# Score products and streams' outputs of an HGRN layer as quarters of 32 stationary columns

## The chip, the cores and the metric

The kernel runs on one core of a Trainium2 chip. The metric is the device time of one execution in microseconds, the median of several runs. The program computes one inference step of a small streaming audio encoder in one launch.

## The reference, cut to what matters

The trunk has two layers, each a token mixer followed by a convolutional feed-forward part. The mixer of the second layer is HGRN2, a gated linear recurrence; it is the only part that the change touches. There are 1024 frames of one new stream and 16 frames of each of 8 running streams: 1152 frames, 9 chunks of 128 (the last chunk holds the running streams). There are 8 heads of 128 key and 128 value channels. For each head and block of 16 frames:

```
bcum = cumsum(log_f)
decay = where(mask, exp(minimum(bcum[t] - bcum[s], 0)), 0)
scores = einsum('bhtk,bhsk,bhtsk->bhts', qc, kc, decay)
o = scores @ ic + (qc * exp(bcum)) @ s
s = exp(b_last) * s + (kc * exp(b_last - bcum)).T @ ic
```

All matrices are fp32, and the result has to be about that exact.

## The kernel before, in words

Tensors lie with features on the 128 partitions and the 1152 frames along the free dimension. The kernel doesn't use the reference's blocks of 16. For a head it builds the scores of a whole 128x128 chunk by levels of a binary tree: level 0 is the diagonal, and level l joins neighbouring groups of 2^(l-1) frames, keys from the first and queries from the second. Between levels DVE multiplies keys and queries in place by the decay of a group (`raised`, L3241 and L3243). After each product DVE copies from PSUM, under a mask of that level, what belongs to it into `SC` (`pick`, L3221; `picks`, L3311). What the mask leaves out is computed and never read.

Products of levels 0 and 1 are one fp32 matmul of 128 stationary key columns and 128 moving query columns for each of 9 chunks (`scores`, L1649). Levels 2 to 7 are done two at a time (`joined`, L1661; J2, J4 and J6 below). There DVE and ScalarE (ACT) lay out the queries in six planes, 192 columns a chunk (`widened`, L3269 and L3275), and one matmul of 128 stationary and 192 moving columns a chunk gives both levels. A joined product has a part A (chunks 0 to 4) and a part B (4 chunks for J2, 3 for J4 and J6). J4's part B has one more plain product for the streams' chunk (L1665). A part of a product, or an L0 or L1, is called a block here.

The output of a head (`outputs`) is values times `SC` (L1716), plus the carried state times the queries for chunks 1 to 7 (L1718). For the last chunk it adds 8 small products, one for each running stream: its 128x128 state `SIN` stationary and its 16 query columns moving (L1722).

Between these blocks PE runs the layer's large projections, which are the bulk of its work: `part` (L1605), with F, Q, V and G of 1024x128 weights for each head. Operands are split into high and low fp32r halves, XH, XL, WH and WL, and a row is three matmuls of 384 moving columns with one stationary tile. The order of parts and blocks is written by hand: in a middle head G(0-2), sums of the head before (L1735), G(2-3), L0, G(3-5), L1, G(5-8), J2A, V(0-1), J2B, V(1-3), value transposes (L1676), V(3-6), J4A, V(6-8), J4B, F(0-6), J6A, F(6-8), J6B, Q(0-3), key transposes (L1688), Q(3-5), state steps (L1706) and the streams' states (L1698, two halves of 64 rows), Q(5-8), outputs. Heads 6 and 7 have other orders.

A projection starts when DVE has read the one before it out of its three banks (`projected`, L3191, 384 columns an instruction; `a_bank` and `a_free` tell PE). A block waits for DVE's last step on its keys and queries (`kq`, `q_wide`) and for its PSUM banks (`s_free`, two places). After each block one semaphore, `s_full`, goes up with its last matmul. Reciprocals of the head before (`inverse`, L3335) and the gate (L3342) run on DVE between these steps. An fp32 matmul leaves two records in the trace, one for each pass, each with a weight load (PEld).

The kernel has one other place with column-tiled matmuls: the depthwise convolution of the first layer, `convolved` (L1422), with 64 stationary columns at a time going to PSUM partitions 0 to 63 and 64 to 127 in turn, and 40 moving columns.

Of the kernel before, what the change touches and what calls it, by code (L numbers as in the profile page):

```python
# [12 lines left out]
P = 128  # L13
D = 1024
SEQ = 1024
NB, NS = 8, 16
T = SEQ + NB * NS
# [8 lines left out]
BLK = 32  # L26
# [14 lines left out]
PCH = SEQ // P  # L41
# [66 lines left out]
JOINED = (2, 4, 6)  # L108
A_CHUNKS = 5
WIDE = 6 * P // 4  # L110
# [62 lines left out]
def small_place(what):  # L173
    return 1 if what in NARROW else 0
# [36 lines left out]
def build(nc, d_w, d_x, d_par, d_taps, d_ffp, d_fhist, d_chist, d_state, d_const, d_mask,  # L211
          o_y, o_convp, o_convs, o_hgp, o_hgs, o_ffn):
    with ExitStack() as ctx:
# [64 lines left out]
        def cut(*shape, of=None):  # L278
            n = 1
            for s in shape:  # L280
                n *= s
            v = HGA[:, at[0]:at[0] + n]
            at[0] += n
            assert at[0] <= ARENA_F, at[0]
            if len(shape) == 2:
                v = v.rearrange("p (a b) -> p a b", a=shape[0])
            return v
# [51 lines left out]
        QFS = [cut(T, of=HGA) for _ in range(2)]  # L339
        KRS = [cut(T, of=HGA) for _ in range(2)]  # L340
# [9 lines left out]
        SIN = cut(NB, P, of=HGA)  # L350
# [234 lines left out]
        def small(what):  # L585

            p = small_place(what)
            return FLAT[:, SMALL_AT[p]:SMALL_AT[p] + (SEQ if p else T)]
# [10 lines left out]
        def chunk(what, c):  # L599
            return small(what)[:, c * P:(c + 1) * P]  # L600

        def part_chunks(l, part):


            if part == "A":
                return 0, A_CHUNKS
            return A_CHUNKS, TCH if l < JOINED[1] else PCH

        def wide(h, part):


            if part == "A":
                return X[:, KD - 1, 0:A_CHUNKS * WIDE]
            home = X[:, KD - 2, :] if h < HEADS - 1 else QFS[h % 2 ^ 1]
            return home[:, 0:(TCH - A_CHUNKS) * WIDE]

        def joined_out(l, part, i, n=1):

            at = SMALL_AT[small_place(f"J{l}{part}")] + 2 * P * i
            return FLAT[:, at:at + 2 * P * n]  # L620
# [111 lines left out]
        def emptied_small(eng, what, h):  # L732

            eng.wait_ge(s_free[small_place(what)], small_rank(what, h) + 1)
# [5 lines left out]
        def emptied_big(eng, what, h):  # L740

            eng.wait_ge(a_free, big_no(what, h) + 1)
# [483 lines left out]
        def _(pe):  # L1226
# [331 lines left out]
            def ln_row(j, c, k):  # L1558

                s = (U_PW2 + j) % 2  # L1560
                pe.wait_ge(ln_lo, KD * c + k + 1)
                wh, wl = WH[:, s, k * P:(k + 1) * P], WL[:, s, k * P:(k + 1) * P]
                for q, (w, x) in enumerate(((wh, XH), (wh, XL), (wl, XH))):
                    ins = nc.tensor.matmul(ps_bank(T_PW2 + j, c), w, x[:, k, third(c)],  # L1564
                                           start=(k == 0 and q == 0), stop=(k == KD - 1 and q == 2),
                                           skip_group_check=True)
                return ins
# [5 lines left out]
            for j in range(2):  # L1573
                for k in range(KD):
                    ins = ln_row(j, NCH - 1, k)
# [52 lines left out]
            def take(what, h):  # L1628

                n = small_rank(what, h)  # L1630
                if n:
                    pe.wait_ge(s_free[small_place(what)], n)
                elif small_place(what):
                    pe.wait_ge(mb_free, M_HG + 3)
                else:
                    emptied_big(pe, "Q", 0)

            def scores(l, h):

                if l == 0:  # L1640
                    emptied_big(pe, "Q", h)
                elif h == 0:
                    emptied_big(pe, "V", h)
                pe.wait_ge(kq, h * (LEVELS + 1) + l + 1)
                what = f"L{l}"
                take(what, h)
                for c in range(TCH):
                    a = slice(c * P, (c + 1) * P)
                    ins = nc.tensor.matmul(chunk(what, c), KRS[h % 2][:, a], QFS[h % 2][:, a], start=True, stop=True)  # L1649
                ins.then_inc(s_full, 1)  # L1650

            def joined(l, part, h):

                n = 2 * JOINED.index(l) + (part == "B")
                pe.wait_ge(kq, h * (LEVELS + 1) + 3 + n)
                pe.wait_ge(q_wide, 2 * len(JOINED) * h + n + 1)
                take(f"J{l}{part}", h)
                c0, c1 = part_chunks(l, part)
                for c in range(c0, c1):
                    q = wide(h, part)[:, (c - c0) * WIDE:(c - c0 + 1) * WIDE]  # L1660
                    ins = nc.tensor.matmul(joined_out(l, part, c - c0)[:, 0:WIDE], KRS[h % 2][:, c * P:(c + 1) * P], q,  # L1661
                                           start=True, stop=True)
                if (l, part) == (JOINED[1], "B"):
                    a = slice(PCH * P, T)
                    ins = nc.tensor.matmul(joined_out(l, part, PCH - c0)[:, 0:P], KRS[h % 2][:, a], QFS[h % 2][:, a],  # L1665
                                           start=True, stop=True)
                ins.then_inc(s_full, 1)

            def values(h):
# [39 lines left out]
            def outputs(h):  # L1709

                emptied_small(pe, "DS", h)
                pe.wait_ge(state_in, 16 * (h + 1))
                take("O", h)
                q = QFS[h % 2]
                for c in range(TCH):
                    nc.tensor.matmul(chunk("O", c), VT[:, c, :], SC[:, c, :], start=True, stop=c in (0, PCH))  # L1716
                    if 0 < c < PCH:
                        nc.tensor.matmul(chunk("O", c), ST[:, c - 1, :], q[:, c * P:(c + 1) * P],  # L1718
                                         start=False, stop=True)
                for b in range(NB):  # L1720
                    a = PCH * P + b * NS
                    ins = nc.tensor.matmul(chunk("O", PCH)[:, b * NS:(b + 1) * NS], SIN[:, b, :],  # L1722
                                           q[:, a:a + NS], start=False, stop=True, skip_group_check=True)
                ins.then_inc(s_full, 1)

            def sums(h):
# [14 lines left out]
            part("Q", 0, 5, KD)  # L1741
            first_values()
            scores(0, 0)
            part("G", 0, 0, 4)
            scores(1, 0)
            part("G", 0, 4, KD)
            for h in range(HEADS - 2):
                if h:
                    part("G", h, 0, 2)
                    sums(h - 1)  # L1750
                    part("G", h, 2, 3)
                    scores(0, h)
                    part("G", h, 3, 5)
                    scores(1, h)
                    part("G", h, 5, KD)
                joined(2, "A", h)
                part("V", h + 1, 0, 1)
                joined(2, "B", h)
                part("V", h + 1, 1, 3)
                values(h)  # L1760
                part("V", h + 1, 3, 6)
                joined(4, "A", h)
                part("V", h + 1, 6, KD)
                joined(4, "B", h)
                part("F", h + 1, 0, 6)
                joined(6, "A", h)
                part("F", h + 1, 6, KD)
                joined(6, "B", h)
                part("Q", h + 1, 0, 3)
                keys(h)  # L1770
                part("Q", h + 1, 3, 5)
                state_steps(h)
                stream_states(h)
                part("Q", h + 1, 5, KD)
                outputs(h)

            h = HEADS - 2
# [24 lines left out]
            stream_states(h)  # L1802
            part("Q", h + 1, 5, KD)
            outputs(h)

            h = HEADS - 1
# [47 lines left out]
            stream_states(h)  # L1854
            first_out(4, 6, lows=False)
            outputs(h)
            first_out(0, 1, highs=False)
            sums(h)
# [1795 lines left out]
```

## Time and profile before

| | |
|---|---|
| time, median of 3 runs | 2660.12 us (2658.79 to 2665.41) |
| the profiled execution's own time | 2661.12 us |
| its span, first to last instruction | 2659.3 us |
| mean granted TensorE clock | 0.996 of full |
| PE busy | 2612.0 us |
| DVE busy | 2185.4 us |

PE is TensorE's matmuls, PEld its weight loads, DVE is VectorE, ACT is ScalarE, POOL is GpSimd. Busy time is the union of an engine's records. The HGRN layer with its projections runs from 1161.6 to about 1790 us. Matmul records overlap each other, since they are pipelined and their ends are modelled; their starts tell more than their durations. Releasers are inferred from semaphores.

### The profile page before, as it was taken

What the parts mean: (1) busy time and instruction counts of PE and PEld (TensorE: products, weight loads), DVE (VectorE), ACT (ScalarE), POOL (GpSimd) and SP (SyncE); (2) the same over time, 40 slices, a digit from 0 to 9 for tenths busy, and PEclk for the clock granted to TensorE, in tenths of its full rate; (3) what the DMA queues carried; (4) which work ended last, traced back from release to release, by engine and by line L of the source; (5) the groups of instructions that cost most, each with busy time, mean ns of one, the idle gap of its engine ahead of it and who ended that gap; (6) DMA issues with size and microseconds to landing.
All of it is one profiled execution on the core that took longest, in us unless ns stands there. A gap on an engine that the chain in (4) does not pass through costs nothing.

```text
span 2659.3 us, 46160 instructions
## 1 busy us (share of the span) xinstructions
PE 2612.0 (98%) x18796; PEld 2563.5 (96%) x18796; DVE 2185.4 (82%) x2653; ACT 963.5 (36%) x1593; POOL 1494.2 (56%) x1184
## 2 busy tenths in 40 slices
PE   8999999999999999999999999999999999999998
PEld 8999899999999999999999999989999999999998
DVE  8887778999999898776777777896899999989875
ACT  4012635444444334331222122132444444442433
POOL 4224576777777579762111212127577777765995
PEclk9999999999999999999999999999999999999999
DMA  5333252222111523131111111115322221243231
GB/s 161 66 72 57 100 201 103 70 75 74 69 70 72 215 92 119 54 131 33 42 49 41 49 42 49 41 65 189 137 75 75 75 73 69 74 189 111 84 102 72
DMA packets 162402, 235.08 MB, mean 88 GB/s; under 512 B 77584, under 2 KB 112400, under 8 KB 162192
## 3 DMA queue, kind: packets, MB, share of 16 engines
q1 hardware_dynamic: 81680, 158.36, 17.9%
q10 hardware_dynamic: 80512, 73.78, 8.4%
q8 instruction: 149, 2.44, 0.4%
q14 instruction: 61, 0.50, 0.1%
HBM read 172.91 MB, written 59.20 MB: 87 GB/s over the span
## 4 chain that ended last, share of the span: by engine, by line
PE 91%; DVE 6%; issue 1%; ACT 0%; POOL 0%; DMA 0%; DVEq 0%; ACTq 0%; POOLq 0%
PE BANKS L1283 37%; PE BANKS L1377 13%; PE BANKS L1605 13%; PE BANKS L1243 13%; PE BANKS L1879 3%; PE BANKS L1661 2%; PE BANKS L1422 2%; PE BANKS L1649 1%; PE BANKS L1564 1%; DVE XL L2617 1%; PE BANKS L1716 1%; DVE HGA L3241 1%; PE BANKS L1735 1%; DVE XB_B L3083 1%; PE BANKS L1706 1%
## 5 line engine op out<-in xcount | busy, mean ns | idle before, releaser
L1283 PE MATMUL BANKS<-XB_A,OPS 128*128 128x288 f32 x3432 | 511.2, 297 | 0.0
L1283 PEld LDWEIGHTS BANKS<-XB_A,OPS 128*128 128x128 f32 x3432 | 473.4, 189 | 3.6 <-issue 1.0
L1283 PE MATMUL BANKS<-XB_B,OPS 128*128 128x288 f32 x2904 | 437.2, 296 | 0.0
L998 POOL TENSOR_TENSOR SMALL<-WRAW 128x1 f32<-128x1 f32 x76 | 20.4, 268 | 696.5 <-PE BANKS L1605 455.5
L1283 PEld LDWEIGHTS BANKS<-XB_B,OPS 128*128 128x128 f32 x2904 | 404.1, 189 | 0.0
L3032 DVE SCALAR_TENSOR_TENSOR C<-U,HGA,C 128x1168 f32<-128x1168 f32 x176 | 274.1, 1578 | 36.0 <-ACT C L2283 34.5
L1028 POOL TENSOR_TENSOR OPS<-RAW,OPS 128x512 fp32r<-128x512 f32 x126 | 164.3, 1317 | 200.4 <-ACT OPS L2190 200.4
L1028 POOL TENSOR_TENSOR OPS<-TMP,OPS 128x512 fp32r<-128x512 f32 x168 | 223.2, 1339 | 50.9 <-ACT OPS L2190 50.9
L3104 DVE TENSOR_TENSOR X<-BANKS,X 128x576 f32<-128x576 f32 x224 | 167.8, 750 | 68.0 <-PE BANKS L1377 67.8
L2190 ACT ACTIVATE OPS<-TMP 128x512 fp32r<-128x512 f32 x168 | 106.2, 633 | 283.9 <-POOL TMP L1022 180.6
L1001 POOL TENSOR_TENSOR WL<-WRAW,WH 128x1024 fp32r<-128x1024 f32 x76 | 189.3, 2491 | 6.1
L1605 PE MATMUL BANKS<-XH,WH 128*128 128x384 f32 x744 | 186.7, 355 | 0.7 <-issue 0.4
L1605 PE MATMUL BANKS<-XL,WH 128*128 128x384 f32 x744 | 169.5, 335 | 0.0
L1605 PE MATMUL BANKS<-XH,WL 128*128 128x384 f32 x744 | 169.1, 334 | 0.0
L1283 PE MATMUL BANKS<-XB_X,OPS 128*128 128x288 f32 x1056 | 169.0, 295 | 0.0
L1022 POOL TENSOR_TENSOR TMP<-RAW,TMP 128x512 f32<-128x512 f32 x84 | 151.9, 1809 | 9.3
L1022 POOL TENSOR_TENSOR TMP<-RAW 128x512 f32<-128x512 f32 x84 | 155.1, 1846 | 3.3
L1283 PEld LDWEIGHTS BANKS<-XB_X,OPS 128*128 128x128 f32 x1056 | 150.6, 189 | 0.0
L1605 PEld LDWEIGHTS BANKS<-XH,WH 128*128 128x128 f32 x744 | 129.9, 188 | 14.7 <-issue 9.3
L1605 PEld LDWEIGHTS BANKS<-XL,WH 128*128 128x128 f32 x744 | 133.0, 188 | 0.0
L1605 PEld LDWEIGHTS BANKS<-XH,WL 128*128 128x128 f32 x744 | 132.8, 188 | 0.0
L2283 ACT ACTIVATE C<-U,HGA 128x1168 f32<-128x1168 f32 x88 | 119.6, 1359 | 35.3 <-DVE U L3021 35.0
(368 smaller groups left out, 5981.7 us busy)
## 6 DMA issues: line engine op xcount, KB each, us to landing
RAW<-in_w SPq DMA_DIRECT2D x84, 512.0 KB, 4.2
WRAW<-in_w SPq DMA_DIRECT2D x68, 512.0 KB, 3.6
g_kept<-C ACTq DMA_DIRECT2D x44, 512.0 KB, 2.6
x_kept<-X ACTq DMA_DIRECT2D x24, 576.0 KB, 3.0
XB_BF<-x_kept SPq DMA_DIRECT2D x16, 576.0 KB, 7.8
XB_BF<-g_kept SPq DMA_DIRECT2D x32, 288.0 KB, 4.8
WAY_BF<-g_kept SPq DMA_DIRECT2D x32, 288.0 KB, 4.8
WRAW<-in_w SPq DMA_DIRECT2D x32, 256.0 KB, 3.0
```

Source lines behind the costliest of these rows:

```text
L1001: nc.gpsimd.tensor_tensor(WL[:, s, :], WRAW[:, s, :], WH[:, s, :].bitcast(F32), ALU.subtract).then_inc(w_split, 1)
L1022: nc.gpsimd.tensor_tensor(tmp(out), a, b, how).then_inc(op_sum, 1)
L1028: nc.gpsimd.tensor_tensor(op(r)[:, 1], source, op(r)[:, 0].bitcast(F32), ALU.subtract).then_inc(op_lo, 1)
L1243: ins = nc.tensor.matmul(ps_bank(n, c), w, x[:, third(c)], start=(k == 0 and q == 0), stop=(k == last and q == 2), skip_group_check=betwee ...
L1283: ins = nc.tensor.matmul(out[:, cols], w[:, a, p, :], x[:, b, cols], start=s in OPENS and p == 0 and q == 0, stop=p == PAIRS - 1 and q == ...
L1377: ins = nc.tensor.matmul(out[:, cols], w[:, a, p, :], x[:, b, cols], start=s in OPENS and p == 0 and k == 0, stop=p == 1 and k == 2, skip_ ...
L1605: ins = nc.tensor.matmul(big_place(what, h)[:, c, :], w, x[:, k, third(c)], start=(k == 0 and q == 0), stop=(k == KD - 1 and q == 2), skip ...
L1879: ins = nc.tensor.matmul(ps_bank(T_HG + m, c), w, x[:, k, third(c)], start=(k == 0 and q == 0), stop=(k == KD - 1 and q == 2), skip_group_ ...
L2190: A(op(r)[:, 0], source, ACT.Copy).then_inc(op_hi, 1)
L2283: A(C[:, half, :], U[:, half, 2:EXT], ACT.Identity, bias=CB[:, at:at + 1], scale=FFP[:, at, FW2:FW2 + 1]).then_inc(tap_done, 1)
L3032: return V.scalar_tensor_tensor(out=C[:, half, :], in0=U[:, half, k:k + CE], scalar=FFP[:, at, k:k + 1], in1=C[:, half, :], op0=ALU.mult, ...
L3104: V.tensor_tensor(x, way_region(n, s, ab), x, ALU.add).then_inc(read_v, 1)
```

## The change

`scores` and the plain product in J4B become four matmuls a chunk: the 32 key columns of a quarter are stationary, the 32 query columns of the same quarter move, and the result goes to that quarter's 32 PSUM partitions. The masks of these levels keep nothing outside of the four squares on the diagonal. J2 and J4 become four matmuls a chunk, each quarter of the keys with its 48 of the 192 widened columns. J6, whose groups are 32 frames, takes for each key quarter only the planes that are read: planes 3 and 5 and, apart, plane 0 for quarter 0, planes 1 and 4 for quarter 1, and plane 2 for quarter 2; quarter 3 is stationary nowhere. The streams' outputs become four matmuls of 32 stationary state columns each with the same 16 moving columns. The first L0 (head 0), and both parts of the first J2 (head 0), stay whole. The other engines' programs are untouched.

```diff
--- before.py
+++ after.py
@@ -1635,6 +1635,21 @@
                 else:
                     emptied_big(pe, "Q", 0)
 
+            QUARTERS = [slice(a, a + BLK) for a in range(0, P, BLK)]
+
+            LAST_PLANES = ((0, slice(3, 6, 2)), (1, slice(1, 5, 3)), (2, slice(2, 3)), (0, slice(0, 1)))
+
+            def planes(v):
+
+                return v.rearrange("p (f m) -> p f m", f=6)
+
+            def near_scores(out, h, c, quarters=QUARTERS):
+
+                k, q = KRS[h % 2][:, c * P:(c + 1) * P], QFS[h % 2][:, c * P:(c + 1) * P]
+                for own in quarters:
+                    ins = nc.tensor.matmul(out[own, own], k[:, own], q[:, own], start=True, stop=True)
+                return ins
+
             def scores(l, h):
 
                 if l == 0:
@@ -1645,8 +1660,7 @@
                 what = f"L{l}"
                 take(what, h)
                 for c in range(TCH):
-                    a = slice(c * P, (c + 1) * P)
-                    ins = nc.tensor.matmul(chunk(what, c), KRS[h % 2][:, a], QFS[h % 2][:, a], start=True, stop=True)
+                    ins = near_scores(chunk(what, c), h, c, QUARTERS if l or h else (slice(0, P),))
                 ins.then_inc(s_full, 1)
 
             def joined(l, part, h):
@@ -1658,12 +1672,18 @@
                 c0, c1 = part_chunks(l, part)
                 for c in range(c0, c1):
                     q = wide(h, part)[:, (c - c0) * WIDE:(c - c0 + 1) * WIDE]
-                    ins = nc.tensor.matmul(joined_out(l, part, c - c0)[:, 0:WIDE], KRS[h % 2][:, c * P:(c + 1) * P], q,
-                                           start=True, stop=True)
+                    out, k = joined_out(l, part, c - c0)[:, 0:WIDE], KRS[h % 2][:, c * P:(c + 1) * P]
+                    if h == 0 and l == JOINED[0]:
+                        ins = nc.tensor.matmul(out, k, q, start=True, stop=True)
+                    elif l == JOINED[-1]:
+                        for j, of in LAST_PLANES:
+                            own = QUARTERS[j]
+                            ins = nc.tensor.matmul(planes(out)[own, of], k[:, own], planes(q)[:, of], start=True, stop=True)
+                    else:
+                        for own, of in zip(QUARTERS, [slice(a, a + WIDE // 4) for a in range(0, WIDE, WIDE // 4)]):
+                            ins = nc.tensor.matmul(out[own, of], k[:, own], q[:, of], start=True, stop=True)
                 if (l, part) == (JOINED[1], "B"):
-                    a = slice(PCH * P, T)
-                    ins = nc.tensor.matmul(joined_out(l, part, PCH - c0)[:, 0:P], KRS[h % 2][:, a], QFS[h % 2][:, a],
-                                           start=True, stop=True)
+                    ins = near_scores(joined_out(l, part, PCH - c0)[:, 0:P], h, PCH)
                 ins.then_inc(s_full, 1)
 
             def values(h):
@@ -1719,8 +1739,9 @@
                                          start=False, stop=True)
                 for b in range(NB):
                     a = PCH * P + b * NS
-                    ins = nc.tensor.matmul(chunk("O", PCH)[:, b * NS:(b + 1) * NS], SIN[:, b, :],
-                                           q[:, a:a + NS], start=False, stop=True, skip_group_check=True)
+                    for own in QUARTERS:
+                        ins = nc.tensor.matmul(chunk("O", PCH)[own, b * NS:(b + 1) * NS], SIN[:, b, own],
+                                               q[:, a:a + NS], start=False, stop=True, skip_group_check=True)
                 ins.then_inc(s_full, 1)
 
             def sums(h):
```

## Rows read from the trace of the kernel before

**Rows 1.** The page, span and busy time of PE, its loads and DVE

```profile
span 2659.3 us, 46160 instructions
...
PE 2612.0 (98%) x18796; PEld 2563.5 (96%) x18796; DVE 2185.4 (82%) x2653; ACT 963.5 (36%) x1593; POOL 1494.2 (56%) x1184
```

**Rows 2.** Windows: length, busy PE, PEld, DVE, ACT, POOL, granted clock, DMA

```profile
1358.00:1434.00 76.00, 75.81 (x470) 72.83 (x469) 56.27 (x104) 16.20 (x18) 14.21 (x12) 1.00 0.14 43
...
1737.00:1790.00 53.00, 48.87 (x289) 44.06 (x288) 47.99 (x87) 21.91 (x24) 12.43 (x10) 0.97 0.18 60
```

**Rows 3.** Groups by form on PE, records x: busy us, mean ns

```profile
L1661 PE MATMUL BANKS<-X,HGA 128*128 128x192 f32 x380 | 69.3, 327 | 2.1 <-DVE HGA L3221 1.2 <-DVE X L3275 0.6 <-ACT X L2513 0.3
...
L1661 PE MATMUL BANKS<-HGA 128*128 128x192 f32 x20 | 3.8, 330 | 0.4 <-DVE HGA L3311 0.4
```

**Rows 4.** Timeline of PE, head 4: L0, J2A, streams' outputs; start, length

```profile
1433.93 2.17 PE L1649 MATMUL BANKS<-HGA 128*128 128x128 f32 x18
...
1436.47 0.70 PE L1605 MATMUL BANKS<-XL,WH 128*128 128x384 f32 x3
...
1445.81 1.79 PE L1661 MATMUL BANKS<-X,HGA 128*128 128x192 f32 x10
...
1447.96 0.68 PE L1605 MATMUL BANKS<-XL,WH 128*128 128x384 f32 x3
...
1501.70 1.86 PE L1722 MATMUL BANKS<-HGA 128*128 128x16 f32 x16
...
1504.02 0.68 PE L1605 MATMUL BANKS<-XL,WH 128*128 128x384 f32 x3
```

**Rows 5.** Windows, L1422 alone: length, busy PE with records, clock, DMA

```profile
252.00:254.00 2.00, 2.00 (x76) 1.00 0.04 8
252.00:256.00 4.00, 4.00 (x144) 1.00 0.05 8
263.00:264.00 1.00, 1.00 (x22) 0.50 0.81 119
263.00:266.00 3.00, 3.00 (x60) 0.50 0.27 40
```

**Rows 6.** Timeline of PE around one part of the convolution

```profile
85.47 0.69 PE L1243 MATMUL BANKS<-XH,WL 128*128 128x384 f32 x3
86.08 2.53 PE L1422 MATMUL BANKS<-HGA 128*64 128x40 f32 x80
88.54 0.79 PE L1243 MATMUL BANKS<-XH,WH 128*128 128x384 f32 x3
89.17 0.68 PE L1243 MATMUL BANKS<-XL,WH 128*128 128x384 f32 x3
```

**Rows 7.** Timeline of head 4, DVE's steps and PE's loads behind them

```profile
1433.72 2.55 DVE L3335 RECIPROCAL HGA<-HGA 128x384 f32<-128x384 f32 x1 [2.48 <-ACT HGA L2470]
...
1437.42 1.46 DVE L3221 COPY_PREDICATED HGA<-HGA,BANKS 128x1152 f32<-128x1152 uint8 x1
...
1439.00 2.08 PEld L1649 LDWEIGHTS BANKS<-HGA 128*128 128x128 f32 x18
...
1444.07 1.45 DVE L3221 COPY_PREDICATED HGA<-HGA,BANKS 128x1152 f32<-128x1152 uint8 x1
...
1446.02 1.49 DVE L3191 TENSOR_TENSOR HGA<-BANKS,RSTD 128x384 f32<-128x384 f32 x3 [0.50 <-PE BANKS L1605]
...
1465.83 0.19 PEld L1605 LDWEIGHTS BANKS<-XH,WH 128*128 128x128 f32 x1 [0.28 <-DVE HGA L3191]
...
1486.20 0.53 PEld L1688 LDWEIGHTS BANKS<-CONST,HGA 128*128 128x128 f32 x5 [0.47 <-DVE HGA L3243]
```

**Rows 8.** Timeline of PE, head 0: the streams' states by row halves

```profile
1262.54 1.95 PE L1706 MATMUL BANKS<-HGA 128*128 128x128 f32 x16
1264.42 1.13 PE L1698 MATMUL BANKS<-HGA 64*128 64x512 f32 x4
...
1266.12 0.34 PE L1605 MATMUL BANKS<-XL,WH 128*128 128x384 f32 x1
```

## The prediction

> **What bounds the kernel now.** I read the page first: TensorE (PE) is busy 98% of the span and VectorE (DVE) 82% [rows 1]. That alone does not say that an instruction less on PE is time less, so I read the stage of the change next, by stretches. In a middle head of the HGRN layer PE is busy 75.8 of 76.0 us and DVE 56.3; in the last head PE is busy 48.9 of 53.0 and DVE 48.0 [rows 2]. So heads 0 to 6 are PE's, and head 7 is a chain in which DVE has the larger part. Third, the groups by form, to see what the change can touch: the joined products are 400 records (380 + 20), thus 200 fp32 matmuls of two passes each, 25 a head [rows 3]. Last, the timeline, for what one matmul costs when the next one is ready, and for what DVE has finished just before PE wants it.
>
> **What a matmul costs now.** A record's own duration overlaps with its neighbours', so I go by starts. A row of three 384-column products takes 0.52 us from its start to the next row's. From the first record of J2A to the second row behind it are 2.15 us; less one row, 1.63 us for 10 records, 0.163 a pass, **0.325 us a chunk**. The same for L0: 2.54 - 0.52 = 2.02 us for 18, **0.224 a chunk**; and for the streams' 16 in O: 2.32 - 0.52 = 1.80, **0.225 each** [rows 4]. 128 moving columns and 16 cost the same, so there the pass waits for its weight load (128 columns, 0.112 us); at 192 columns it is bound by what streams (0.85 ns a column).
>
> **What a tiled matmul costs.** The nearest rows are the convolution's: 128x64 stationary halves with 40 moving columns. At the full clock a window of 4 us holds 68 passes more than one of 2 us: **29 ns a pass, 58 ns a matmul** [rows 5]. A full width needs 112 a pass, so this is what half a load (56) costs if the two halves of the array work side by side. Is it the array or the issuing that sets the pace? At half the clock 2 us more hold 38 passes instead of 68 [rows 5]: the pace follows the array's clock, so issuing can do at least 29 ns a pass and may do much better. By the array alone a quarter's load takes 28 ns (a quarter of 112) and four quarters run at once: two passes, 2 x 28 / 4 = 14 ns a matmul. So a quarter costs between 14 and 58 ns. The row is tiled two ways and bound by its loads; the new form is tiled four ways, with four times the instructions of the full form for half the array time or less, so neither end is its own. I take the middle, **36 ns**. The Trainium skill, TensorEngine Tiling, Instruction Overhead, gives every matmul an overhead of about 60 cycles and advises against tiling along a dimension that is already small. My estimate from it is 25 ns a pass at 2.4 GHz, 50 a quarter, which would leave 4 us of the gain; the trace allows it, but has nothing closer than 29.
>
> **What a change of tiling costs.** The full row at 85.47 has the array for 0.52 us, and the tiled block starts 0.09 after that; its 80 passes at 29 ns are 2.33 of the 2.46 us to the next row, 0.13 more; that row takes 0.63 instead of 0.52, 0.11 more [rows 6]. Together **0.33 us a block**. The blocks of full width pay none of it now: in [rows 4] the rows around them close up. The change makes tiled 15 blocks of L0 and L1, 14 of J2, 16 of J4, 16 of J6 and 8 of O, 69 in all, nearly all between rows of full width: some 22 us of changes of mode, which the smaller matmuls have to earn first.
>
> **Block by block**, old less new, with 4 x 0.036 = 0.144 a chunk and 0.33 a block. L0 and L1: 2.01 - 1.63 = 0.39 each. J2A (5 chunks): 1.63 - 1.05 = 0.58. J2B (4): 1.30 - 0.91 = 0.39. J4A 0.58. J4B (3 and a near one): 1.20 - 0.91 = 0.29. J6 is different: quarter 0 streams 64 and 32 columns, 96 x 2 passes x 0.85 ns = 0.163 a chunk however cheap the rest; J6A 1.63 - 1.14 = 0.49, J6B (3) 0.98 - 0.82 = 0.16. O's streams: 1.80 - 1.48 = 0.32. That is 3.6 us a head on PE's own account.
>
> **How much of it PE keeps.** PE has the time free but does not everywhere find DVE ready. (a) L1's products go to the banks of L0's, which DVE's pick frees: it ends at 1438.88 (1437.42 + 1.46), and PE loads L1's first weights at 1439.00. Just so J2A waits for the pick of L1, which ends at 1445.52, and begins at 1445.81 [rows 4, 7]. From the reciprocal at 1433.72 to that pick DVE has work without a pause of note. So of the 0.78 that L0 and L1 give, some 0.24 is kept. (b) Behind J2A, J4B and J6B stands the next projection, whose banks DVE frees by reading out the one just done: 1.49 us from 1446.02, thus to 1447.51, with PE's third bank wanted at 1447.65. Of J2A's 0.58, 0.15 is kept. At J4B PE already waits 0.28 us for this; J4B and J6B keep nothing. (c) PE waits 0.47 us for DVE ahead of the key transposes as it is [rows 7]; that chain starts from the end of the F projection, so it moves with it and takes nothing from what stands before. J2B, J4A, J6A and O lie inside projections or well ahead of their readers: 0.39 + 0.58 + 0.49 + 0.32 kept. Sum 2.17 us a head: heads 1 to 5 give 10.9. Head 0 (L0 and J2 unchanged): J4A, J6A and O, 1.4. Head 6 has its joined blocks closer together, and its J4A and J6A come within a microsecond of DVE: I give it 1.2. Head 7: O alone, 0.4. Sum 13.9 us.
>
> What else moves: no DMA and no wait is added, DVE's picks read the same planes, the semaphore still comes from each block's last matmul. PE gets 398 chunks x 6 = 2388 more passes, 13% of its 18796 records; their code loads lie on queues that are nearly idle. I cost these at nothing; if the code came late, it would be seen as PE's "issue" time.
>
> The profiled execution took 2661.12 us (span 2659.3 and 1.8 around it), 1.0 over the median of the three runs. 2661.1 - 13.9 = 2647.2, or by the median 2646.2; I forecast **2647 us**.
>
> **Rivals.**
> *Array pace.* If issuing is never in the way: 14 ns a quarter, 21 where 48 columns stream (48 x 2 x 0.85 / 4). Kept: J2B 0.63, J4A 0.87, J6A 0.49, O 0.97, and 0.39 as above for L0, L1 and J2A, 3.35 a head; 22 us in all with the outer heads, **2639**. For it: down to 29 ns a pass nothing in the trace shows issuing as a limit. Against: it asks for 16 instructions in about 60 ns, for blocks of up to 72 passes.
> *Issue floor.* If PE starts a pass at best a little closer than the 29 ns it now keeps up, say 25, a quarter costs 50. L0, L1 and O then become dearer by 0.12 or 0.13 each, J2B gives 0.17, J4A and J6A 0.30 each, J2A its 0.15: 0.55 a head, some 4 us, **2657**. The trace neither shows nor excludes it. The Trainium skill, TensorE: Matmul & The Clock Gate, Back-to-back issue gap, has such a floor of about 25 ns from start to start.
> *DVE takes the rest.* If DVE's order holds PE at J2B, J4A or J6A too, as in head 7, only O and a little of the others stay, 5 us, **2656**.
> *Slower.* If a quarter is no cheaper than a half, 58 ns, L0, L1 and O lose 0.42 each (23 blocks, 9.6 us), J4B and J6B 0.06, J2A and J4A and J6A win 0.13: 7 us slower, 2668. The row-half block of the streams' states also shows a dearer change of mode: from 1262.54, 16 x 0.112 on, to 1266.12 less 0.52 are 1.27 us, of which four 512-column passes, two at a time, stream 0.87; 0.41 is left [rows 8]. With 0.41 instead of 0.33, 69 blocks add 5 us: **2673**. This rival decides from about 53 ns a quarter on, where the sum is zero.
> That the change does nothing is excluded: 398 chunks are issued otherwise.
>
> **Chances.** Forecast 0.33, array pace 0.22, issue floor 0.18, DVE 0.13, slower 0.14. What a measurement of this kernel can tell from no change is about 0.3%, 8 us (2652 to 2668). Faster 0.55 (the first two), same 0.31, slower 0.14. Range 2637 to 2668: it takes in all but the slower case and the tail below array pace. The likeliest alone: 2642 to 2653.
>
> **What would show it.** In the changed profile: the timeline's starts in J4A and L1 give the price of a quarter (36 ns: J4A's five chunks in about 1.05 us to the next row with the change of mode); weight loads of the first full row behind a block start some 0.13 us after its last matmul; PE's waits for DVE L3191, and for the picks ahead of J2A and L1, grow by what I have called lost; a head in the middle lasts about 73.9 instead of 76.0 us. The prediction is wrong if a quarter costs over 45 ns, or if the waits grow by more than the 1.4 us a head.

## The result, and the profile after

The changed kernel took **2634.72 us** in the median of four runs (2633.32 to 2637.11); the kernel before, beside it, 2659.45 (2658.64 to 2665.41). The ratio is 0.9903, 95% interval 0.9886 to 0.992: faster by 1.0%. The forecast was 2647, its range 2637 to 2668; the time lies 2.3 us below the range. The direction was right, the size not: 13.9 us were forecast; 24.7 came between the medians and 27.8 between the profiled spans. The rival "array pace" (2639) was nearer than the forecast.

The profiled execution took 2633.32 us. Its page, to be read against [rows 1]:

```profile
span 2631.5 us, 50936 instructions
...
PE 2566.3 (98%) x21184; PEld 2496.5 (95%) x21184; DVE 2189.0 (83%) x2653; ACT 963.3 (37%) x1593; POOL 1495.6 (57%) x1184
```

PE has exactly the 2388 passes more that were counted, is 46 us less busy and still 98% busy; the span is 27.8 us shorter. From the start of L0 in head 0 to the end of the HGRN stage (where the products of L1900 start, L1879 before) the trace loses 26.7 us. A middle head lasts from one SUM product (L1756; L1735 before) to the next. Windows of that length, of after and then of before:

```profile
1418.00:1490.37 72.37, 70.06 (x782) 63.93 (x781) 55.78 (x103) 16.21 (x19) 14.21 (x12) 1.00 0.14 47
```
```profile
1429.73:1505.70 75.97, 75.76 (x470) 72.79 (x469) 56.27 (x103) 16.20 (x19) 14.23 (x12) 1.00 0.14 43
```

That is 3.60 us a head, at the full granted clock in both, and PE is now idle for 2.3 us of it where it was idle for 0.2. The idle time has releasers; the waits of PE over the stage in the changed kernel (total us, times, longest):

```profile
PE BANKS L1684 <- DVE HGA L3242: 7.6, 7, 2.1
PE BANKS L1650 <- DVE HGA L3242: 4.7, 6, 0.8
...
PE BANKS L1605 <- DVE HGA L3212: 2.5, 7, 0.8
```

L1684 is the joined quarters of J2 and J4 (L1681 those of J6), L1650 the near ones, L3242 the pick (L3221 before), L3212 the read-out of a projection (L3191 before). Where they stand in the middle head is in its timeline, which answers to [rows 4] and [rows 7] (called head 4 there; with the heads counted from 0, as everywhere else, it is head 3):

```profile
1422.68 0.83 PE L1650 MATMUL BANKS<-HGA 128*32 128x32 f32 x72
1423.44 0.79 PE L1605 MATMUL BANKS<-XH,WH 128*128 128x384 f32 x3
1424.07 0.68 PE L1605 MATMUL BANKS<-XL,WH 128*128 128x384 f32 x3
...
1426.05 1.42 DVE L3242 COPY_PREDICATED HGA<-HGA,BANKS 128x1152 f32<-128x1152 uint8 x1
1427.37 2.53 DVE L3356 RECIPROCAL HGA<-HGA 128x384 f32<-128x384 f32 x1
1427.62 0.82 PE L1650 MATMUL BANKS<-HGA 128*32 128x32 f32 x72 [0.78 <-DVE HGA L3242]
...
1432.65 1.44 DVE L3242 COPY_PREDICATED HGA<-HGA,BANKS 128x1152 f32<-128x1152 uint8 x1
1433.98 1.47 DVE L3212 TENSOR_TENSOR HGA<-BANKS,RSTD 128x384 f32<-128x384 f32 x3
1434.24 0.63 PE L1684 MATMUL BANKS<-X,HGA 128*32 128x48 f32 x40 [0.92 <-DVE HGA L3242]
...
1446.05 0.69 PE L1605 MATMUL BANKS<-XH,WL 128*128 128x384 f32 x3
1446.66 0.63 PE L1684 MATMUL BANKS<-X,HGA 128*32 128x48 f32 x40
1447.23 0.81 PE L1605 MATMUL BANKS<-XH,WH 128*128 128x384 f32 x3
1447.87 0.69 PE L1605 MATMUL BANKS<-XL,WH 128*128 128x384 f32 x3
...
1450.58 0.46 PE L1684 MATMUL BANKS<-X,HGA 128*32 128x48 f32 x24
1450.68 1.49 DVE L3212 TENSOR_TENSOR HGA<-BANKS,RSTD 128x384 f32<-128x384 f32 x3 [2.11 <-PE BANKS L1605]
1450.86 0.24 PE L1650 MATMUL BANKS<-HGA 128*32 128x32 f32 x8
1451.39 1.28 PE L1605 MATMUL BANKS<-XH,WH 128*128 128x384 f32 x3 [0.29 <-DVE HGA L3212]
...
1461.44 1.06 PE L1681 MATMUL BANKS<-X,HGA 128*32 128x64 f32 x40
...
1463.06 0.68 PE L1605 MATMUL BANKS<-XL,WH 128*128 128x384 f32 x3
...
1487.76 0.74 PE L1743 MATMUL BANKS<-HGA 128*32 128x16 f32 x64
...
1489.05 0.68 PE L1605 MATMUL BANKS<-XL,WH 128*128 128x384 f32 x3
```

How to read a block's cost here: a row that follows another closely starts 0.52 us after it. J4A's predecessor starts at 1446.05, so its slot ends at 1446.57; J4A starts at 1446.66, 0.09 later; the second row behind it starts at 1447.87, so the first one's slot began at 1447.35. J4A costs 1447.35 - 1446.57 = **0.78 us**. It cost 1.63. The same reading (from the block's start to the second row, less 0.52, plus the 0.09 to 0.10 ahead of it) gives 0.97 for L0 (2.02 before), 1.19 for J6A (1.63), 0.87 for O (1.80). J2B is 0.68 (1.30). Two blocks begin late: L1 stands 0.78 us and J2A 0.92 us until the pick before them ends. The row behind J4B waits for its banks. PE stands 0.29 us ahead of its first product. The third product, by its single record, starts at 1452.22, just behind the read-out that ends at 1452.17 (1450.68 + 1.49). Before, only that last wait was there, with 0.28 us [rows 7]. It sets the price in both kernels: J4B costs 1.50 us as it did.

L0's 72 passes begin at 1422.68, and by the single records the last one starts 634 ns later: 17.6 ns a quarter. Eight passes (one chunk of four quarters) take 84 ns at the very start, then 63 to 64, once 92, and from there 66 to 67: **8.0 to 8.4 ns a pass**. O's quarters, with 16 moving columns instead of 32, take the same 63 to 67. J4A's, with 48, take 85, which is about what their streaming would take four at a time (8 x 48 x 0.85 / 4 = 82, an estimate from the 0.85 ns a column of the full width).

How the 3.60 us of the middle head come about, as the change of the time between neighbouring marks (starts of blocks) of the two traces:

```
L0 -> L1   -0.23     J2B -> values' transposes  -0.72     J6A -> J6B              -0.43
L1 -> J2A  -0.09     these -> J4A               +0.10     J6B -> key transposes   -0.11
J2A -> J2B -0.48     J4A -> J4B                 -0.84     O -> SUM                -0.92
                     J4B -> J6A                  0.00     SUM -> next L0          +0.10
```

O is taken from its first product (L1736); from the key transposes to it nothing changes. Blocks in quarters start 0.10 us behind their slot, and the segments of 0.10 or 0.11 are that. Head 0 gives 3.24 (forecast 1.4), heads 1 to 5 3.6 each (2.17), head 6 4.42 (1.2), head 7 with what follows it 1.09 (0.4).

### The profile page after: what moved, and what is told of

It reads as the page before. It is cut to its first block and busy times, and to the rows that moved or that the text cites. A ratio compares the mean times of both kernels' runs of the same rounds, so it can differ in the third digit from the quotient of the medians.

```text
span 2631.5 us, 50936 instructions
## 1 busy us (share of the span) xinstructions
PE 2566.3 (98%) x21184; PEld 2496.5 (95%) x21184; DVE 2189.0 (83%) x2653; ACT 963.3 (37%) x1593; POOL 1495.6 (57%) x1184
```

## The experiments

My theory after the result: **the array alone sets the price of a quarter, as its four column groups load and stream side by side (about 8 ns a pass); 0.33 us for a change of tiling holds; what a block saves is lost where DVE's picks or the third bank are late.** Rivals were that the gain comes from the L and J2 blocks after all, that issuing sets the pace, that the change of mode is cheaper or paid once only, and that B parts contribute. "Head" is the time from SUM to SUM of a middle head: 75.97 before, 72.37 after.

**Three parts, each alone.** First only the plain products: L0, L1 and the one in J4B.

```diff
-                    if h == 0 and l == JOINED[0]:
-                        ins = nc.tensor.matmul(out, k, q, start=True, stop=True)
...
+                    ins = nc.tensor.matmul(out, k, q, start=True, stop=True)
...
-                    for own in QUARTERS:
-                        ins = nc.tensor.matmul(chunk("O", PCH)[own, b * NS:(b + 1) * NS], SIN[:, b, own],
-                                               q[:, a:a + NS], start=False, stop=True, skip_group_check=True)
+                    ins = nc.tensor.matmul(chunk("O", PCH)[:, b * NS:(b + 1) * NS], SIN[:, b, :],
+                                           q[:, a:a + NS], start=False, stop=True, skip_group_check=True)
```

> Quarters in L0, L1 and J4's plain product alone; J2, J4, J6 and the streams' products whole. Theory A (DVE's order takes most of what L0 and L1 save): an L0 falls from 2.01 to 0.97 us of PE time, but PE then waits for DVE's picks ahead of L1 and J2A, and a middle head gets only some 0.3 us shorter: 2 to 3 us faster than before. Rival F (every block's saving counts in full): 1.05 us for each of 15 blocks, 16 us faster.

Measured: 2660.35 against 2660.13 us, ratio 0.9995 (0.9986 to 1.0005): nothing. The head lasts 75.82, 0.15 less. L0 costs 0.97 us, 1.05 less than before, and this is what becomes of it:

```profile
1513.46 0.82 PE L1650 MATMUL BANKS<-HGA 128*32 128x32 f32 x72 [0.78 <-DVE HGA L3233]
...
1520.08 1.86 PE L1676 MATMUL BANKS<-X,HGA 128*128 128x192 f32 x10 [0.90 <-DVE HGA L3233]
```

PE arrives early at L1 and waits 0.78 us for the pick of L0 (L3233 here), arrives early again at J2A and waits 0.90 us for the pick of L1. Two blocks that each save one microsecond save a head 0.15. I had allowed 2 to 3 us in all; it is nearer to none.

Then the joined products alone (L0, L1, the plain one of J4B and O whole), and the streams' outputs alone (all scores whole). The edit is shown for L0 and L1; the other blocks are put back to the form of before in the same way:

```diff
-                    ins = near_scores(chunk(what, c), h, c, QUARTERS if l or h else (slice(0, P),))
+                    ins = near_scores(chunk(what, c), h, c, (slice(0, P),))
```

> Quarters in J2, J4 and J6 alone; L0, L1, J4's plain product and the streams' whole. Theory A: J2B 0.62, J4A 0.84 and J6A 0.43 are kept, J2A, J4B and J6B are lost to the next projection's third bank: about 2.0 us a middle head, 13 us in all. Rival F: 3.9 us a head, 29 us.

> Quarters in the streams' outputs alone. Both theories: the 8 products fall from 1.80 to 0.56 us and 0.33 for the change of mode, and nobody else is in the way: 0.9 us a head, 7 us in all.

Measured: joined 2648.84, ratio 0.9956 (0.994 to 0.9973), head -1.98; streams 2654.79, 0.998 (0.9971 to 0.9989), head -0.92. The three parts alone give 0.15 + 1.98 + 0.92 = 3.05 us a head, together 3.60. The 0.55 more is at J2A. Its cost, with the waits on both sides, falls by 0.12 us where L1 is whole (1.63 before, 1.51 here) and by 0.66 where L1 is in quarters (2.77 in the first of these runs, 2.11 with all changed). Without the smaller L1, J2A gives back to the banks most of what its quarters save. With it, PE stands ahead of J2A, and the read-out (L3212 at 1433.98 in after's rows) is under way before J2A starts at 1434.24, so less of it is left to wait for behind.

**What sets the price of a quarter?** The same quarters in another order: all chunks of quarter 0, then of quarter 1, and so on, in L0 and L1. The same 72 passes and loads, but neighbours now want the same columns of the array.

```diff
-                for c in range(TCH):
-                    ins = near_scores(chunk(what, c), h, c, QUARTERS if l or h else (slice(0, P),))
+                for own in QUARTERS if l or h else (slice(0, P),):
+                    for c in range(TCH):
+                        ins = near_scores(chunk(what, c), h, c, (own,))
```

> As the changed kernel, but L0 and L1 go quarter by quarter: all 9 chunks of quarter 0, then all of quarter 1, and so on. The same 72 passes. Theory A (a quarter's passes wait for its weight loads, 32 ns each, and only different quarters run side by side): the 18 passes of one quarter follow each other, some 0.58 us a quarter, 2.3 us and 0.33 a block. Rival I (the pace of 9 ns is the issue of instructions): no change, 0.97 us a block.

```profile
1501.90 2.17 PE L1650 MATMUL BANKS<-HGA 128*32 128x32 f32 x72
1504.00 0.79 PE L1605 MATMUL BANKS<-XH,WH 128*128 128x384 f32 x3
1504.63 0.68 PE L1605 MATMUL BANKS<-XL,WH 128*128 128x384 f32 x3
```

The block costs 1504.63 - 0.52 - 1501.90 + 0.09 = 2.30 us instead of 0.97; the time is 2645.85 us (one run), the head 73.59. By the single records a pass starts 31.7 ns after the one before it in its quarter. At each of the three changes of quarter some passes of both run side by side, which saves about 0.1 us each time; so the last pass starts after 1.97 us, and 0.33 is left for the change of tiling. (2.63 was expected, without that overlap.) So a quarter's pass lasts 32 ns, and 8 ns is that divided by four: **the four column groups work side by side, but only where neighbouring instructions belong to different ones.** Fewer columns alone bring nothing: whole, the block cost 2.02.

Then halves of 64 columns instead of quarters, two side by side (J6 stays; L0, L1 and O take `HALVES` for `QUARTERS` like J2 and J4 here):

```diff
+            HALVES = [slice(a, a + 2 * BLK) for a in range(0, P, 2 * BLK)]
...
-                        for own, of in zip(QUARTERS, [slice(a, a + WIDE // 4) for a in range(0, WIDE, WIDE // 4)]):
+                        for own, of in zip(HALVES, [slice(a, a + WIDE // 2) for a in range(0, WIDE, WIDE // 2)]):
```

> As the changed kernel, but halves of 64 stationary columns in L0, L1, J2, J4 and the streams' outputs (J6 as in the changed kernel). Half as many passes, each with twice the load. Theory A (weight loads, or what streams, set the pace in each column group): 58 ns a half, L0 9 x 0.117 + 0.33 = 1.38 us; J4A 5 x 0.163 + 0.33 = 1.15; the streams 1.26. Rival I (issue sets the pace, 9 ns a pass): L0 0.32 + 0.33 = 0.65 us, J4A 0.5, the streams 0.6.

```profile
1500.55 1.27 PE L1651 MATMUL BANKS<-HGA 128*64 128x64 f32 x36
...
1502.38 0.68 PE L1605 MATMUL BANKS<-XL,WH 128*128 128x384 f32 x3
```

L0 costs 1.40 us: less 0.33, 36 passes at 30 ns, which is the convolution's price [rows 5]; 2640.87 us (one run). Halving the width quarters the time per pass (112, 30, 8 ns): each step halves the load and doubles the number side by side.

**Is issuing in the way?** Each chunk's quarters of L0 and L1 done twice, so 144 passes in a block:

```diff
-                    ins = near_scores(chunk(what, c), h, c, QUARTERS if l or h else (slice(0, P),))
+                    for _ in range(2 if l or h else 1):
+                        ins = near_scores(chunk(what, c), h, c, QUARTERS if l or h else (slice(0, P),))
```

> As the changed kernel, but each quarter product of L0 and L1 is issued twice (second over the first). The block grows by what 72 more passes cost without a change of mode: 0.58 us if the array's 8 ns hold on, 0.60 to 0.64 if the pace of the block's end (8.4 to 9 ns) is what issuing can keep up, over 1.0 if the block lived on a queue filled ahead.

L0 costs 1.57 us, 0.60 more for 72 passes more: 8.3 ns a pass. A pass is a weight load and a matmul, so PE takes instructions at 4.2 ns each, and no run shows whether it could take them faster. What I had not expected stands in two of the L1 blocks of this kernel only:

```profile
1505.76 1.57 PE L1650 MATMUL BANKS<-HGA 128*32 128x32 f32 x132 [0.20 <-DVE HGA L3243]
1509.51 0.32 PE L1650 MATMUL BANKS<-HGA 128*32 128x32 f32 x12 [2.18 <-issue]
1509.76 0.79 PE L1605 MATMUL BANKS<-XH,WH 128*128 128x384 f32 x3
```

PE stops for 2.18 us in the middle of a block with nothing to wait for ("issue"); the block costs 4.49 us, the kernel 2647.93 (one run). More on this in the last section.

**The change of mode.** In L0 and L1 every other chunk whole, so that the tiling changes within the block:

```diff
-                    ins = near_scores(chunk(what, c), h, c, QUARTERS if l or h else (slice(0, P),))
+                    ins = near_scores(chunk(what, c), h, c, QUARTERS if (l or h) and c % 2 == 0 else (slice(0, P),))
```

> As the changed kernel, but chunks 1, 3, 5 and 7 of L0 and L1 are whole, so that a block changes between tiled and whole 10 times instead of 2. Theory A (0.33 us for each pair of changes, whatever stands beside it): 5 x 0.070 + 4 x 0.224 + 5 x 0.33 = 2.9 us a block. Rival: the 0.33 is the cost of leaving fp32r rows; inside an fp32 block the changes are nearly free, about 1.6 us.

```profile
1504.40 2.73 PE L1650 MATMUL BANKS<-HGA 128*32 128x32 f32 x48
...
1507.70 0.51 PE L1605 MATMUL BANKS<-XL,WH 128*128 128x384 f32 x2
```

1507.70 - 0.52 - 1504.40 + 0.09 = 2.87 us. Five stretches of quarters at 0.33, their 20 quarters at 0.0176 and four whole chunks at 0.224 make 1.65 + 0.35 + 0.90 = 2.90. So 0.33 us is paid for each tiled stretch between full-width ones, and a block with every other chunk in quarters is dearer than one with none (2.02). 2654.0 us (one run).

**The parts that should give nothing.** J4B and J6B whole again:

```diff
-                    if h == 0 and l == JOINED[0]:
+                    if (h == 0 and l == JOINED[0]) or (l > JOINED[0] and part == "B"):
...
-                    ins = near_scores(joined_out(l, part, PCH - c0)[:, 0:P], h, PCH)
+                    ins = near_scores(joined_out(l, part, PCH - c0)[:, 0:P], h, PCH, (slice(0, P),))
```

> As the changed kernel, but J4B (with its plain product) and J6B are whole again. Theory A: what they save is lost in front of the next projection's third bank, so the kernel is no slower than the changed one, within 1 us. Rival F: J4B's 0.8 and J6B's 0.4 us come back, 8 to 10 us slower than the changed kernel.

2633.49 us, ratio 0.9897 (0.988 to 0.9915); head 72.37, as with all changed. J4B costs 1.50 us whole and in quarters: DVE's read-out of the projection before decides when the next one gets its third bank.

**DVE's order.** If the waits at L1 and J2A are DVE's, work that nobody wants yet can be moved behind the picks. The two reciprocals of the head before go behind the picks of J2 and the streams' values, its last step ahead of the norm:

```diff
-                if h:
+                late = 0 < h < HEADS - 2
+                if h and not late:
                     inverse(h - 1, 0)
                 own(h)
-                if h:
+                if h and not late:
                     inverse(h - 1, 1)
...
+                if late:
+                    inverse(h - 1, 0)
                 stream_values(h)
-                if 0 < h < HEADS - 2:
-                    inverse(h - 1, 2)
+                if late:
+                    inverse(h - 1, 1)
...
-                if 0 < h < HEADS - 2:
+                if late:
+                    inverse(h - 1, 2)
                     normed(h - 1)
```

> The changed kernel with another order on DVE in heads 1 to 5: the three reciprocals of the head before no longer stand ahead of L0's and L1's picks, but one behind J2's picks, one behind the streams' values, one behind J4's picks. TensorE's program is that of the changed kernel. Theory A (PE waits 0.85 us ahead of L1 and 0.98 ahead of J2A for that chain): both waits go, up to 1.8 us a head less, 9 us in all, some 2626 us, unless the reciprocals delay the read-out of the V projection, whose readers have about 4 us of room. Rival: DVE's work as a whole sets the head's length, the wait only moves to the V or F projection, and the time stays at 2635.

2630.79 us, ratio to before 0.9881 (0.9863 to 0.9899); the changed kernel run again beside it gave 2636.32 and 0.9902 (0.9884 to 0.992), with a head of 72.37 to 72.40:

> The changed kernel again, beside the run with the other DVE order: 2633 to 2636 us, a middle head of 72.4 us.

The intervals of the two overlap, so the times alone do not carry it; the traces do. The head went to 70.95 and both waits are gone:

```profile
1497.75 0.83 PE L1650 MATMUL BANKS<-HGA 128*32 128x32 f32 x72
...
1503.42 0.63 PE L1684 MATMUL BANKS<-X,HGA 128*32 128x48 f32 x40
1504.23 1.28 PE L1605 MATMUL BANKS<-XH,WH 128*128 128x384 f32 x3 [0.18 <-DVE HGA L3212]
```

L1 costs 0.98 us instead of 1.81. But the row behind J2A now stands for its banks, 0.18 us for the first and the rest for the third: J2A costs 1.50 (2.11 with all changed), where 0.78 would be its matmuls with the change of tiling. So 1.42 us a head came of the 1.8 hoped for.

**The banks' order too.** The first two rows of each projection bank by bank (for each bank both rows, three products each) instead of product by product, so that the third bank is wanted later. This on top of the last, and by itself on the kernel before:

```diff
-                    for q, (w, x) in enumerate(((wh, XH), (wh, XL), (wl, XH))):
-                        for c in range(NCH):
-                            if k == 0 and q == 0 and a > 1:
+                    near = k0 == 0 and k < min(2, k1)
...
+                    group = [(c, j, q) for c in range(NCH) for j in range(min(2, k1)) for q in range(3)] if near else [
+                        (c, k, q) for q in range(3) for c in range(NCH)]
+                    for c, j, q in group:
...
+                            if j == 0 and q == 0 and a > 1:
```

> The kernel with the other DVE order, and each projection begins bank by bank: the first two rows of a part (the first, where it has only one) go through bank 0 whole, then bank 1, then bank 2, the same matmuls in another order. Theory A: what J2A, J4B and J6B save is lost in front of the third bank, which DVE frees last; now it is wanted 0.7 to 1.7 us later, so 0.7 + 0.8 + 0.65 = 2.1 us a head come back, 14 us in all, some 2617 us. Rival: DVE (some 57 of 71 us busy) is so close that the wait moves to the next of its results: no more than 3 us.

> The kernel before the change, with the same order of banks and nothing else. Its blocks cover DVE's read-out but for 0.28 us at J4B and 0.49 at J6B. Theory A: that much comes back, up to 0.5 us a head, 3 us in all, some 2657 us: the read-out costs little until the blocks get short. Rival: the order of banks is worth as much here as behind the changed blocks.

On top: **2622.62 us** (2621.98 to 2624.62), ratio 0.9855 (0.984 to 0.987), the fastest of all; the head 69.92, 1.03 less where I expected 2.1. On the kernel before: 2659.3, ratio 0.9992 (0.9984 to 1.0001), head -0.32. The missing microsecond is in two places. J2A, J4B and J6B fall from 1.50 to 0.99 us each, 0.51 and not 0.65 to 0.8, as the waits for the first bank stay (0.18, 0.29 and 0.10 us). And PE's own wait ahead of the key transposes grows. Three rows show it: the kernel before, then both orders on top of the change, then the banks' order alone on the kernel before:

```profile
1486.20 1.20 PE L1688 MATMUL BANKS<-CONST,HGA 128*128 128x128 f32 x9 [0.15 <-DVE HGA L3243]
```
```profile
1536.27 1.20 PE L1715 MATMUL BANKS<-CONST,HGA 128*128 128x128 f32 x9 [0.67 <-DVE HGA L3271]
```
```profile
1485.61 1.09 PE L1695 MATMUL BANKS<-CONST,HGA 128*128 128x128 f32 x8 [0.64 <-DVE HGA L3250]
```

(The 0.47 us of [rows 7] is the idle time of the weight loads there, not PE's.) DVE's chain to these transposes starts from the end of the F projection, ahead of J6B, so what J6B saves comes back as a wait: all of its 0.51 us on top, and 0.47 of the 0.50 in the kernel before. There the banks' order won 0.80 us behind J4B and J6B, and only J4B's 0.30 was kept.

## Why the prediction was wrong

**What failed: the size of one term, in "What a tiled matmul costs": "I take the middle, 36 ns".** A quarter costs 17.6 ns in L0, about 22 in the joined blocks (0.78 - 0.33 over 20) and 17 in O (0.87 - 0.33 over 32). With 0.071, 0.088 and 0.069 us a chunk in place of 0.144, and all other steps as on record, J2B keeps 0.63, J4A 0.85, J6A 0.49 and O 0.9, with 0.39 for L0, L1 and J2A: 3.26 us a head instead of 2.17. The measured 3.60 is 1.43 above the forecast, of which the price makes 1.1. The bounds, 14 and 58, were right; the choice between them was not. Two rows spoke for the lower end. At half the clock the halves' pace halved [rows 5], so the array was what limited them; and 29 ns is about what half a load costs two at a time (56 / 2). The one thing against it, that 16 instructions in 60 ns might be too many, had no row for it: I let a doubt without a row take half the way between the bounds. By "array pace" the pass should last 28 ns for a 32-column load; it lasts 32, so a quarter costs 16 and not 14, and the slower stretches within the block (84 and 92 ns, then 66 to 67 for eight passes) make it 17.6. That rival's own sum has a slip: O would keep 1.80 - 32 x 0.014 - 0.33 = 1.02 and not 0.97, which moves its 2639 by 0.4 us.

The "issue floor" (25 ns a pass) is excluded: eight passes take 64 ns. The Trainium skill, TensorEngine Tiling (Array Packing), Instruction Overhead, gives each matmul some 60 cycles of overhead and advises against tiling along a dimension that is already small. As a pace, the trace does not agree: with 16 and 32 moving columns two passes and their loads take about 17 ns, some 42 cycles at 2.4 GHz, and cutting the products in four makes the block cheaper by half.

**What else was off.** (b) J2A kept 0.48 instead of 0.15: I took the read-out of G to run after J2A's start as before (it began 0.21 us behind it), but with the wait that L1's saving makes ahead of J2A it begins 0.26 us before it. The part-by-part runs show this as the 0.55 us a head that no part has alone. The ends were undervalued, head 0 by 1.8 us, head 6 by 3.2 and head 7 by 0.7. In head 0 J4A, J6A and O at the true price make 2.2 instead of 1.4, and L1, for which I gave nothing, keeps all of its saving: from L1's start to J2A's the trace has 8.28 us before and 7.11 after, and with the plain products alone head 0 is 1.07 us shorter. In head 6 I took away most of the gain for DVE, whose lateness there was only argued. Between the same marks L0 and L1 keep 1.43 us, J2A 0.56, J2B 0.62, J4A 0.84, J4B 0.54, J6B 0.21 and O 0.92; only from J6A to J6B it gets longer, by 0.70 us, where PE stands 0.78 us for the read-out (L3212).

Head 6 differs between executions. PE stands there 2.1 us ahead of J2A (1.24 before) in all six traces in which L0 and L1 are in quarters as in the changed kernel and DVE has its old order in this head. In five of them the granted clock then falls to half (1.2 of 2.4 GHz) for 3.4 us; the profile of the changed kernel that is read here is the sixth. First its row, then those of the changed kernel run again (the second is length, busy PE, PEld, DVE, ACT, POOL, clock):

```profile
1652.97 0.63 PE L1684 MATMUL BANKS<-X,HGA 128*32 128x48 f32 x40 [2.12 <-DVE HGA L3242]
```
```profile
1656.65 0.63 PE L1684 MATMUL BANKS<-X,HGA 128*32 128x48 f32 x40 [2.08 <-DVE HGA L3242]
```
```profile
1658.50:1661.50 3.00, 3.00 (x40) 2.44 (x39) 2.17 (x6) 0.00 (x0) 0.02 (x1) 0.50 0.52 176
```

Head 6 lasts 59.79 us in the first and 60.81 in the second, so its gain is 3.4 us where the clock falls, and 4.42 only where it doesn't. Part of what L0 and L1 save there is paid back that way.

The sign "the waits grow by more than the 1.4 us a head" came true: PE's idle time in a middle head grew by 2.1 us, from 0.2 to 2.3. This follows from the price too. L0 and L1 save 1.05 us each instead of 0.39, and PE can keep 0.32 of it.

**What was right.** The change of tiling: 0.33 us, measured in three ways (0.97 - 0.63 for L0; 2.30 - 1.97 for L0 quarter by quarter; 2.87 for five stretches). (a) L0 and L1: 2.1 us saved on PE, 0.24 forecast to be kept, 0.32 found, and alone 0.15. J4B and J6B nothing, shown by putting them back. J6A 0.49 forecast and 0.43 found, since quarter 0 streams 96 columns whatever the rest costs (0.173 us a chunk for 0.163). (c) The key transposes' wait moved along: PE stands 0.15 us there before and after. The 2388 passes came exactly, and in the changed kernel PE's matmuls show no "issue" gap of note in this layer. "DVE takes the rest" did not come true at J2B, J4A and J6A.

## What to carry to other kernels

Where nothing in the trace shows the limit that one fears, price at the limit that it does show: the array's clocked pace was on record in the convolution's rows, and extrapolating it by width (112, 30, 8 ns a pass) is better than the middle of the bounds. Tile a block of small fp32 matmuls by columns when neighbouring instructions fall in different column groups and the block saves more than 0.33 us, and expect little of the blocks behind which a bank or a pick is late: L0 and L1 alone gave 0.15 us a head, and behind the 2.1 us wait that they leave in head 6 the clock fell in five traces of six. A block's saving counts only up to the next place where the engine waits: then reorder what the other engine does ahead of it, which here gave another 1.4 us a head, and the banks' order another 1.0. After each step look for the next place where PE waits; here it was the key transposes.

## What the runs showed of the hardware

- Column groups of the array load and stream side by side: 32-column quarters in turn take 8.0 to 8.4 ns a pass, one quarter after itself 32 ns. Two 64-column halves in turn take 30 ns a pass. With 16 and with 32 moving columns the pace is the same (63 to 67 ns for eight passes), with 48 it is 85.
- A tiled stretch between full-width matmuls costs 0.33 us beyond its passes.
- PE took loads and matmuls at 4.2 ns an instruction for 144 passes (0.60 us for 144 instructions more).
- The 2.18 us standstill with twice the quarters: it comes in two L1 blocks of 144 passes, 288 instructions, in head 1 (2.14 us) and in head 4 (2.18 us); these heads last 76.6 instead of 72.4 us. No other trace has one in this layer, with 72 passes in these blocks. In the stretch around it, 1500 to 1512 us, the DMA view has three transfers of instructions, and one of them, a packet of 16 KB, starts at 1507.17, just as PE stops, and takes 0.98 us:

```profile
q8 instruction: 3, 0.05, 1.5%
```

  The granted clock was down afterwards, in the window behind it (length, busy PE, PEld, DVE, ACT, POOL, clock), and so it was behind the other standstill:

```profile
1510.00:1513.00 3.00, 3.00 (x12) 3.00 (x12) 2.97 (x7) 1.64 (x3) 0.00 (x0) 0.59 0.02 5
```

  Between the levels of 1.2 and 2.4 GHz, 0.59 of the full one is mostly the lower: PE had stood still for two microseconds, and then ran at half the clock for 3.4 us. The other standstill has such a packet too, from 1285.36 to 1286.57, and PE stops at 1285.79. Both times PE goes on 1.4 us after the packet's end. From the start of one such packet to the next PE goes through 361 records (loads and matmuls) at most elsewhere in the layer, but through 460 up to the packet at 1285.36, and through 499 up to the one at 1502.31, the last ahead of 1507.17. That PE outran its code supply is what this suggests; no run changed the supply alone, so the cause stays argued, not shown. The changed kernel's blocks are half as long and its PE has no such gap, but four times the instructions for a block is not free without limit.
